# Opening stage of a two-layer diffusion backbone: fewer products of ones, another order of products, copies and loads

**Trace summary.** One profiled execution on the slowest core, in us unless ns is written; L12 is line 12 of the kernel. 1 busy time (PEld: TensorE's weight loads), 2 busy tenths in 40 slices (PEclk: granted clock), 3 DMA queues, 4 the chain that ended last, 5 costly groups with the idle time before them and its releaser, 6 DMA issues.

```text
span 2198.6 us, 28996 instructions
## 1 busy us (share of the span) xinstructions
PE 2172.0 (99%) x11991; PEld 1890.9 (86%) x11991; DVE 1364.5 (62%) x1795; ACT 748.9 (34%) x1023; POOL 0.2 (0%) x4
## 2 busy tenths in 40 slices
PE   9999999999999999999999999999999999999998
PEld 7888888987888888788888888888889889999998
DVE  4677777546588873477777767633335566556554
ACT  3322222434322222242222233222224444445443
POOL 0000000000000000000000000000000000000000
PEclk9999999999999999999999999999999999999999
DMA  9555555421455653245555545433334336655653
GB/s 273 163 172 163 170 163 165 125 79 29 126 162 163 176 152 102 87 122 174 164 173 157 166 127 155 125 96 94 95 99 126 96 104 185 183 172 163 182 177 121
DMA packets 474203, 314.77 MB, mean 143 GB/s; under 512 B 9808, under 2 KB 452568, under 8 KB 473816
## 3 DMA queue, kind: packets, MB, share of 16 engines
q1 hardware_dynamic: 454864, 242.38, 37.6%
q10 hardware_dynamic: 19208, 70.54, 10.6%
HBM read 311.83 MB, written 1.05 MB: 142 GB/s over the span
## 4 chain that ended last, share of the span: by engine, by line
PE 92%; DVE 4%; ACT 3%; issue 1%; DVEq 0%; ACTq 0%
PE bank L494 28%; PE bank L496 28%; PE bank L495 28%; PE bank L722 1%; PE bank L757 1%; DVE LO L1164 1%; PE bank L557 1%; ACT HI L873 1%; PE bank L528 1%; ACT G L1064 1%; PE bank L613 1%; PE bank L532 0%; DVE G L1487 0%; DVE Y L1261 0%; DVE TMP L1266 0%
## 5 line engine op out<-in xcount | busy, mean ns | idle before, releaser
L1164 DVE TENSOR_TENSOR LO<-RAW,HI 128x1024 fp32r<-128x1024 f32 (+1 forms) x448 | 539.4, 1204 | 483.2 <-ACT HI L873 483.0
L494 PE MATMUL bank<-Y,HI 128*128 128x512 f32 (+1 forms) x2256 | 786.8, 349 | 0.0
L496 PE MATMUL bank<-Y,LO 128*128 128x512 f32 (+1 forms) x2256 | 784.5, 348 | 0.0
L495 PE MATMUL bank<-Y,HI 128*128 128x512 f32 (+1 forms) x2256 | 784.4, 348 | 0.0
L873 ACT ACTIVATE HI<-RAW 128x1024 fp32r<-128x1024 f32 (+1 forms) x448 | 465.0, 1040 | 589.5 <-PE bank L496 564.5
L494 PEld LDWEIGHTS bank<-Y,HI 128*128 128x128 f32 x2256 | 427.3, 189 | 53.7 <-issue 0.7
L496 PEld LDWEIGHTS bank<-Y,LO 128*128 128x128 f32 x2256 | 427.2, 189 | 53.7
L495 PEld LDWEIGHTS bank<-Y,HI 128*128 128x128 f32 x2256 | 427.3, 189 | 53.5 <-issue 0.2
L1176 DVE SCALAR_TENSOR_TENSOR MODACC<-MODRAW,SC,MODACC 128x1024 f32<-128x1024 f32 x224 | 277.1, 1278 | 0.4
L494 PE MATMUL bank<-Z,HI 128*128 128x512 f32 (+1 forms) x770 | 268.3, 348 | 0.0
L496 PE MATMUL bank<-Z,LO 128*128 128x512 f32 (+1 forms) x770 | 266.9, 347 | 0.0
(11 more groups left out here) (169 smaller groups left out, 1900.2 us busy)
## 6 DMA issues: line engine op xcount, KB each, us to landing
RAW<-in_ffn_w_up_dram SPq DMA_DIRECT2D x176, 512.0 KB, 3.9
MODRAW<-in_w_mod_dram ACTq DMA_DIRECT2D x128, 512.0 KB, 3.8
RAW<-in_w_in_dram SPq DMA_DIRECT2D x128, 512.0 KB, 4.0
RAW<-in_ffn_w_down_dram SPq DMA_DIRECT2D x64, 512.0 KB, 3.6
RAW<-in_ffn_w_down_dram SPq DMA_DIRECT2D x32, 384.0 KB, 3.3
WM<-in_w_mod_dram SPq DMA_DIRECT2D x16, 512.0 KB, 8.7
RAW<-in_w_ret_out_dram SPq DMA_DIRECT2D x16, 512.0 KB, 3.7
RAW<-in_w_conv_out_dram SPq DMA_DIRECT2D x16, 512.0 KB, 3.7
```

The lines of the kernel that those rows point to most:

```text
L494: mm(bank, hi, X[:, k, 0, cols], start=first, stop=False)
L495: mm(bank, hi, X[:, k, 1, cols], start=False, stop=False)
L496: return mm(bank, lo, X[:, k, 0, cols], start=False, stop=end)
L1164: V_.tensor_tensor(LO[v % SLOTS][:, 0:n], RAW[v % SLOTS][:, 0:n], HI[v % SLOTS][:, 0:n].bitcast(F32), ALU.subtract).then_inc(lo_done, 1)
```

**Timings so far.**

- time, median of three: 2202.34 us (2200.43 to 2202.53)
- time of the profiled execution: 2200.42 us
- span of the profiled execution: 2198.6 us
- TensorE busy: 2172.0 us (99% of the span)
- VectorE busy: 1364.5 us (62%)
- ScalarE busy: 748.9 us (34%)
- granted TensorE clock, mean: 0.999
- first product after the opening stage (unit 4) starts at: 68.18 us

**Task.**

```python
def adaln_params(cond, w_mod, b_mod):
    m = jax.nn.silu(cond) @ w_mod + b_mod
    return m.reshape(cond.shape[0], 1, N_MOD, D_MODEL)

def modulated_norm(h, w, mod, i):
    return rmsnorm(h, w) * (1.0 + mod[:, :, 3 * i + 1]) + mod[:, :, 3 * i]

def swiglu(y, w_up, w_down):
    a, b = jnp.split(y @ w_up, 2, axis=-1)
    return (jax.nn.silu(a) * b) @ w_down

def ffn_sublayer(h, mod, i, norm_w, w_up, w_down):
    y = modulated_norm(h, norm_w, mod, i)
    return h + 0.5 * mod[:, :, 3 * i + 2] * swiglu(y, w_up, w_down)
...
        x = ffn_sublayer(x, mod_x, 0, norm_w[l, 0], ffn1_w_up[l], ffn1_w_down[l])
        ctx = ffn_sublayer(ctx, mod_c, 0, norm_w[l, 0], ffn1_w_up[l], ffn1_w_down[l])
```

**Change tried.** Eight `keep_clock` calls with 96 products of ones become five with 33. The sum of norms (`rb_acc`) goes to bank 6, behind the turned vectors, instead of bank 7. Loads `WM` 6 and 7 move behind unit 2 of `w_up`. The products of units 2 and 3 for early k-tiles move forward, between the modulation groups, the split of units 2 and 3 moves forward with them, k-tile 5 is made one group later than k-tile 4, and two copies of VectorE change places.

```diff
--- before.py
+++ after.py
@@ -190,8 +190,8 @@
         after = p.stages[at + 1] if at + 1 < len(p.stages) else None
         if s.kind == "ada":
             s.turn = [p.acc(b) for b in (7, 5, 6, 4, 0, 1, 2, 3)]
-            s.rb_acc = p.acc(7)
             s.vec_acc = p.acc(6)
+            s.rb_acc = p.acc(6)
             s.rows = [[p.acc(4), p.acc(5)] for g in range(4)]
             s.cols_acc = [[p.acc(7), p.acc(7)][::-1] for g in range(4)]
             after.halves = []
@@ -446,9 +446,11 @@
                     load_mod(2)
                     load_mod(3)
                     load_up(1)
-                    for b in range(4, 8):
-                        load_mod(b)
+                    load_mod(4)
+                    load_mod(5)
                     load_up(2)
+                    load_mod(6)
+                    load_mod(7)
                     load_up(3)
                     for b in range(8, 16):
                         load_mod(b)
@@ -567,12 +569,12 @@
 
 
             pe.wait_ge(small_set, 1)
-            keep_clock(28, 3)
+            keep_clock(16, 3)
             pe.wait_ge(keep_landed, 16)
             ident = CK[:, CK_ID:CK_ID + P]
             pe.wait_ge(c_landed, 32)
             nc.tensor.transpose(B[6][:, 0:2 * KT], CROWS[:], ident[0:2 * KT, 0:2 * KT]).then_inc(c_turned, 1)
-            keep_clock(18, 3)
+            keep_clock(6, 3)
             for s in stages:
                 T = s.T
                 if s.kind == "ada":
@@ -641,41 +643,44 @@
                     modulation(1)
                     bank_wait(pe, s.rb_acc)
                     pe.wait_ge(diag_done, 4)
-                    mm(B[7][:], ONES[:], DIAG[:], start=True, stop=True).then_inc(rb0_done, 1)
+                    mm(B[6][:], ONES[:], DIAG[:], start=True, stop=True).then_inc(rb0_done, 1)
                     columns(0, 1)
                     modulation(2)
                     modulation(3)
                     columns(0, 0)
-                    drain_wait(pe, s.vec_acc)
-                    keep_clock(16)
+                    drain_wait(pe, s.rb_acc)
+                    keep_clock(5)
                     first_units((0, 1), (0,))
                     first_units((0, 1), (1,))
                     modulation(4)
                     modulation(5)
+                    first_units((0, 1), (2,))
                     columns(1, 1)
                     modulation(6)
                     modulation(7)
+                    keep_clock(2)
                     columns(1, 0)
-                    keep_clock(12)
-                    first_units((2, 3), (0, 1))
+                    keep_clock(4)
+                    first_units((2,), (0, 1, 2))
+                    first_units((0, 1, 2), (3,))
                     modulation(8)
                     modulation(9)
-                    first_units((0, 1), (2, 3))
+                    first_units((3,), (0, 1))
                     columns(2, 1)
                     modulation(10)
                     modulation(11)
-                    first_units((2, 3), (2, 3))
+                    first_units((3,), (2,))
                     columns(2, 0)
+                    first_units((3,), (3,))
                     modulation(12)
                     modulation(13)
-                    keep_clock(10)
-                    first_units((4,), range(4))
+                    first_units((4,), (0, 1))
                     columns(3, 1)
                     modulation(14)
                     modulation(15)
+                    first_units((4,), (2, 3))
+                    columns(3, 0)
                     first_units((5,), range(4))
-                    columns(3, 0)
-                    keep_clock(12)
                     first_units((6, 7), (0, 1))
                     first_units((6, 7), (2,))
                     first_units((6, 7), (3,))
@@ -987,16 +992,16 @@
                     y0(0)
                     split_upto(1)
                     y0(1)
+                    split_upto(2)
                     rows_out(1, 1)
                     rows_out(1, 0)
-                    split_upto(2)
-                    y0(2)
                     split_upto(3)
-                    y0(3)
+                    y0(2, 3)
                     rows_out(2, 1)
                     rows_out(2, 0)
-                    y0(4, 5)
+                    y0(4)
                     rows_out(3, 1)
+                    y0(5)
                     rows_out(3, 0)
                     y0(6, 7)
                 elif s.kind == "up":
@@ -1350,17 +1355,18 @@
                         for k in ks:
                             dve.wait_ge(x_turned, k + 1)
                             V_.tensor_copy(H[:, k, :], B[s.turn[k].bank][:]).then_inc(drained[s.turn[k].bank], 1)
+                    h_copy(2)
                     dve.wait_ge(x_rooted, 1)
                     V_.reciprocal(RT4[:], RT4[:]).then_inc(x_inverse, 1)
                     dve.wait_ge(x_inverse, 1)
                     for t in range(4):
                         V_.tensor_scalar(DIAG[:, t * P:(t + 1) * P], CK[:, CK_ID:CK_ID + P], RT4[:, t:t + 1], None,
                                          ALU.mult).then_inc(diag_done, 1)
-                    h_copy(2, 4)
                     dve.wait_ge(vec_turned, 2)
                     V_.tensor_copy(VT[:, 0:248], B[6][:, 0:248]).then_inc(drained[6], 1)
+                    h_copy(4)
                     dve.wait_ge(rb0_done, 1)
-                    V_.tensor_copy(RB[:], B[7][:]).then_inc(drained[7], 1)
+                    V_.tensor_copy(RB[:], B[6][:]).then_inc(drained[6], 1)
                     drain_wait(dve, s.rb_acc)
                     xn(0, 1)
                     mods0(0, 1)
@@ -1372,22 +1378,24 @@
                     y0_full(1)
                     split_upto(1)
                     y0_low(1)
+                    split_upto(2)
                     xn(2, 3)
                     mods0(1, 1)
                     mods0(1, 0)
+                    split_upto(3)
                     y0_full(2)
-                    split_upto(2)
                     y0_low(2)
                     y0_full(3)
-                    split_upto(3)
                     y0_low(3)
                     xn(4, 5)
                     mods0(2, 1)
                     xn(6, 7)
                     mods0(2, 0)
-                    y0_full(4, 5)
-                    y0_low(4, 5)
+                    y0_full(4)
+                    y0_low(4)
                     mods0(3, 1)
+                    y0_full(5)
+                    y0_low(5)
                     mods0(3, 0)
                     y0_full(6, 7)
                     y0_low(6, 7)
```

**Estimate beforehand.** Behind the opening stage TensorE was taken to bound the kernel, so opening gains reach the end one for one: 3 + 2 + 5.2, about 10 us, less new waits 9.3, giving 2193.0 us, between 2189.5 and 2198.0.

**Effect.** New time over old: 0.9961, so close to no change.

The kernel after takes 2192.73 us, median of six executions (2190.95 to 2196.94); the kernel before, also over six, 2201.39 us (2200.02 to 2205.36). The medians differ by 8.7 us. The ratio is 0.9961, 95% interval 0.9948 to 0.9974, or 5.7 to 11.4 us less, so the gain is clear of the noise.

What follows compares the result with a forecast made beforehand.

Steps and rivals of the forecast that it cites:

- The start: Opening up to the first k-tiles: 6.4 us of ones go, turns some 4 us earlier, loads take about 1 back; 3 us.
- the landing of the context rows: At the start: the context rows, issued second, take 7.7 us to land, so not all 6.4 us is won.
- ScalarE's squares: At the start: the norms still need these, so the turns come only some 4 us earlier, not 6.4.
- The filled waits: Second group: products of units 2 and 3 fill TensorE's waits for VectorE's low part of k-tile 3; 2 us.
- The late blocks: Two later blocks of ones, 2.43 and 2.79 us, vanish from the chain, replaced by needed products of k-tiles 3 to 5; 5.2 us.
- The sum: Whole opening: 3 + 2 + 5.2, about 10 us, less new waits 9.3; unit 4 near 59 us instead of 68.18.
- The way to the other side: First groups: without ones the clock falls and stays low, 22 us more, end near 2215 us; chance of slower 0.04.

**Why the prediction was right, and where its steps differ.**

**The main cause.** The kernel became 8.7 us faster because useful products took the places of products of ones (tiles of ones whose results nobody reads): neither the removal nor the reordering does it alone. With the old order and the fewer ones, the first unit of products behind the opening (unit 4) started 3.19 us earlier; with the new order and all 96 ones, 0.96 us earlier; with both, 9.06 us (68.18 to 59.12). Only at the start is the removal most of it, 2.10 of 2.60 us; from modulation 12 on (the last group of modulation) it is 1.04 alone, the order 0.03 alone, and both together 4.92. In the old order TensorE had nothing else to do in the late waits for ScalarE's high parts of k-tiles 4 and 6, so about half of the ones' time there was waiting anyway: without them 2.55 us of the blocks' 5.2 came back, and behind the wait of 1.74 us that was left the clock fell to half its rate, which cost 1.5 us. In the new order the products of k-tile 5 run in the second of these waits, TensorE has no gap from 34.3 us to unit 4, and ones there cost their whole length, 4.84 us measured.

**The start, forecast 3 us, measured 2.60 up to the first product with the low part of k-tile 1 (a k-tile is 128 channels of the operand).** The prediction took 6.4 us of ones away, expected the turns (TensorE's transposes of the inputs) some 4 us earlier and the loads of the second modulation pair to take 1 us back. The turns came 4.21 us earlier (13.43 to 9.22), but that the 4 came out was partly luck. The ones gave 4.22 us and not 6.4: the mean of 0.146 us for one of the first ones was the wrong price, as they run slower at first, 7 in a microsecond, and later 11. The slow ones lasted to about 7 us in this execution and to about 5 in the one before, so the 24 taken from the first block gave only 1.53 us. The reason given for 4 in place of 6.4, the landing of the context rows, did not come into play: TensorE turned them without a wait. With the old order and fewer ones, where the turns began at 7.86 us, it did wait for them, 0.19 us. The loads then took back 1.6 us instead of 1: TensorE waited 0.49 and 0.81 us for them, and the second pair was done at 19.18 us instead of 21.79. In these traces the last of those loads then sets the time and not the end of the ones: in the run with the turns at 7.86 us it landed at 18.97 us instead of 18.47, and the low part of k-tile 1 was first used at 26.06 instead of 25.56. ScalarE's squares, the prediction's other reason, ended at 12.7 us in the kernel after, and ScalarE's copies of the turned k-tiles follow them; by the kernel's text the first modulation products wait for the second of these copies, which would explain TensorE's new wait of 1.01 us ahead of them, though the profile names no cause.

**The filled waits, forecast 2 us, measured 1.54.** The prediction named TensorE's wait for the low part of k-tile 3 and products of units 2 and 3 that fill it. That part is off the chain now, and twelve products more are done when modulation 8 begins. But this wait was only 0.17 us long in the kernel before. By the listed waits and ones of the stretch, all waits fell from 1.36 to 0.68 us and the ones from 2.68 to 1.80, and for these ones the prediction had no term: the 1.54 is right in size more than in its reason. The later k-tile 2 behind the split of unit 3 shows as a wait of 0.43 us at 34.26 us. The fewer ones alone bring 0.05 us in this stretch, as waits for the low parts take their place (0.22 and 0.68 us); the order alone brings 1.00.

**The late blocks, forecast 5.2 us, measured 4.92.** The size was right, but that the blocks "stand on the chain and vanish" is not enough of a reason: the chain of waits goes by what ended last, and ones that end just behind a late operand are on it although part of their time would be spent waiting without them. Taken out of the old order they gave back 2.55 us, less 1.5 for the clock. The other half of the sentence, the products of k-tiles 3 to 5 that come in their place, is what makes the 4.92.

**The sum.** Forecast were 9.3 us for the kernel and unit 4 near 59; measured were 8.7 between the medians, and 59.12. The three terms came out 0.40, 0.46 and 0.28 us smaller than forecast, and the 0.9 us held back for new waits covered most of that.

**The way to the other side.** The prediction feared that the clock would fall without the ones and stay low for all 96 products of the first four units, 22 us, and that a shorter fall would eat 2 to 4 us. It did fall, from 20.6 to 24.0 us, and came back, and it ate nothing: with seven products of ones put into the waits ahead of it, it stayed at 1.00 and unit 4 came no earlier (59.29 us), as TensorE waited there for VectorE either way. But the danger was real: with the start's ones put back, and so other waits, the fall came at 27 us, where TensorE carries the chain, and cost 1.95 us; with the old order and fewer ones a fall behind the wait for k-tile 6 cost 1.5.

**What to carry to other kernels.**

Before you price filler work by its time on the chain, ask what the engine would do in its place: as far as it only covers a wait for the next operand, the filler is free and its removal gives nothing, or less if the clock falls behind the wait; if other work is ready, it costs its full length. So move ready work into the waits first and take the filler out with it, as one change: here the parts alone brought the first unit behind the opening 3.2 and 1.0 us forward, together 9.1. And where a stretch of the opening decides, compare the start of the first untouched instruction in two traces rather than the total, which moves by microseconds between executions.

**What the runs showed of the hardware.**

- In the opening the granted clock fell to 0.50 behind waits that were each short. In the kernel after, no wait between 12.7 and 20 us is longer than 1.01 us, but TensorE was busy only 3.11 of the 5 us from 15 to 20; the fall came at about 20.6 us, in the middle of a block of ones. With the old order and the same few ones it came at 21.2 us, behind waits of 1.52, 0.78, 0.24, 0.80 and 0.59 us. The Trainium skill, "TensorE: Matmul & The Clock Gate", section "What's actually happening", says that the gate knows only a half and a full rate and goes by how busy the engine has been recently; the windows of 0.50 and 1.00 and the products 0.43 and 0.23 us apart agree.
- The first ones take a different time in each execution: 32 of them 6.64, 6.73 and 5.28 us in three runs, 56 of them 8.17, 8.41 and 9.16. The granted clock reads 1.00 all the while, so here the spacing of the instructions tells what the column does not. The same section of the Trainium skill's "TensorE: Matmul & The Clock Gate" calls the number of slow products at a kernel's start variable from run to run; these runs agree.
- Behind unit 4 the instructions are the same in all kernels, and yet this part took 2129.0 us with the start's ones put back into the kernel after, 2130.4 in the kernel before, 2132.1 in the kernel after, with the new order and all ones, and with ones in the waits of 16 to 20 us, and 2133.2 with the old order and fewer ones. The falls of the clock at two places, near 890 and near 1965 us, go with it: none in the first, one in the kernel before, two in the others, and the first of them lasts twice as long with the old order and fewer ones. One window of the run with the start's ones put back, where the same wait is there (TensorE is busy 3.05 of 5 us) and the clock stays:

```profile
1960.00:1965.00 5.00, 3.05 (x26) 2.84 (x25) 3.28 (x6) 1.36 (x2) 0.00 (x0) 1.00 0.57 171
```

  So a fall costs some 1.5 us, and it comes behind a wait in one trace and not behind the same wait in another. Executions of one kernel differ too: the spans of 19 of the kernel before went from 2198.3 us at a mean granted clock of 0.999 to 2203.5 at 0.996. What decides it in a given one is not shown here.
